# Down projection: one half unit moved two places later, and the splits of activations issued two units ahead from the eighth unit on

**Profiler page.** One profiled execution on the slowest core, in us unless ns is written; L12 is line 12 of the kernel. 1 busy time (PEld: TensorE's weight loads), 2 busy tenths in 40 slices (PEclk: granted clock), 3 DMA queues, 4 the chain that ended last, 5 costly groups with the idle time before them and its releaser, 6 DMA issues.

```text
span 619.2 us, 9966 instructions
## 1 busy us (share of the span) xinstructions
PE 606.9 (98%) x3710; PEld 532.1 (86%) x3710; DVE 473.9 (77%) x678; ACT 365.0 (59%) x571; POOL 143.9 (23%) x145
## 2 busy tenths in 40 slices
PE   8999999999999999999999999999999999899996
PEld 8888778778787877889989999999999988688885
DVE  3657548656855885978975598888999898999886
ACT  5558338536743853773844566666667655766661
POOL 4313103111310302312021222222222223422213
PEclk9999999999999999999999999999999999899999
DMA  9834223322422254681477988998899879996933
GB/s 275 241 105 127 80 69 103 102 67 68 135 68 68 102 193 157 190 242 35 103 168 145 179 169 163 218 185 177 151 224 192 174 145 180 165 223 168 238 93 136
DMA packets 87785, 93.27 MB, mean 151 GB/s; under 512 B 3049, under 2 KB 72345, under 8 KB 87746
## 3 DMA queue, kind: packets, MB, share of 16 engines
q0 software_dynamic: 26352, 35.15, 33.7%
q1 hardware_dynamic: 61394, 57.59, 29.3%
HBM read 90.62 MB, written 2.12 MB: 150 GB/s over the span
## 4 chain that ended last, share of the span: by engine, by line
PE 84%; DVE 8%; POOL 2%; issue 2%; ACT 2%; DMA 1%; DVEq 0%; SPq 0%; POOLq 0%; ACTq 0%
PE bank L694 75%; PE bank L774 1%; PE bank L836 1%; DVE ws L1940 1%; PE bank L705 1%; DMA gains<-in_norm_mix_pre_dram 1%; POOL grstd L622 1%; PE bank L825 1%; DVE xs L1648 1%; PE bank L765 1%; PE bank L764 1%; POOL work L626 1%; PE bank L815 1%; PE bank L814 1%; DVE work L1818 1%
## 5 line engine op out<-in xcount | busy, mean ns | idle before, releaser
L694 PE MATMUL bank<-hT,ws 128*128 128x256 f32 (+1 forms) x1656 | 295.3, 332 | 0.7 <-DVE work L1626 0.6
L694 PEld LDWEIGHTS bank<-hT,ws 128*128 128x128 f32 x1656 | 245.8, 190 | 28.2 <-issue 2.5
L694 PE MATMUL bank<-yT,ws 128*128 128x256 f32 x864 | 106.8, 283 | 0.0
L694 PEld LDWEIGHTS bank<-yT,ws 128*128 128x128 f32 x864 | 105.2, 192 | 0.2
L694 PE MATMUL bank<-ws,yT 128*128 128x512 f32 x366 | 88.0, 396 | 2.3 <-DVE yT L1916 2.3
L694 PEld LDWEIGHTS bank<-ws,yT 128*128 128x128 f32 x366 | 68.9, 191 | 17.0 <-issue 3.1
L1367 ACT ACTIVATE ws<-raw 128x1024 fp32r<-128x1024 f32 x46 | 48.7, 1059 | 46.1 <-PE bank L694 46.1
L1824 DVE TENSOR_TENSOR ws<-raw,ws 128x1024 fp32r<-128x1024 f32 x46 | 56.1, 1220 | 15.2 <-ACT ws L1367 15.2
L1528 DVE TENSOR_TENSOR ws<-raw,ws 128x1024 fp32r<-128x1024 f32 x47 | 57.5, 1224 | 5.8 <-ACT ws L1105 5.4
L669 POOL DMA_DIRECT2D raw<-in_w_up_dram x27 | 34.7, 1284 | 108.1 <-DVE ws L1824 103.6
L1105 ACT ACTIVATE ws<-raw 128x1024 fp32r<-128x1024 f32 x48 | 50.7, 1058 | 14.8 <-PE bank L694 10.8
(11 more groups left out here) (174 smaller groups left out, 793.5 us busy)
## 6 DMA issues: line engine op xcount, KB each, us to landing
raw<-in_w_in_dram SPq DMA_DIRECT2D x28, 512.0 KB, 4.1
raw<-in_w_up_dram POOLq DMA_DIRECT2D x27, 512.0 KB, 6.5
raw<-in_w_up_dram SPq DMA_DIRECT2D x23, 512.0 KB, 5.9
raw<-in_w_out_dram SPq DMA_DIRECT2D x16, 512.0 KB, 3.3
late<-in_w_up_dram SPq DMA_DIRECT2D x12, 512.0 KB, 6.0
raw<-in_w_down_dram POOLq DMA_DIRECT2D x12, 512.0 KB, 7.0
late<-in_w_up_dram POOLq DMA_DIRECT2D x9, 512.0 KB, 6.2
raw<-in_w_down_dram SPq DMA_DIRECT2D x9, 512.0 KB, 4.5
```

Of the source, the lines that this page charges most:

```text
L694: return nc.tensor.matmul(dst, st, mv, start=start, stop=stop, skip_group_check=onto)
```

**Starting point.**

| what | before |
|---|---|
| median time (3 runs) | 620.61 us |
| profiled execution, span | 619.2 us |
| TensorE matmul busy (L694) | 606.9 us, 98% |
| VectorE busy, whole span | 473.9 us, 77% |
| VectorE busy in 540 to 580 us, per 10 us | 9.83, 9.82, 9.97, 10.00 us |
| ws<-raw,ws low part of weights, L1940 | 1083 ns mean of 28; 1.22 us when full |
| full low part of a share (L1916), full sum after it (L1922, L1926, L1930) | 0.69 us, 0.69 us |
| raw<-in_w_down_dram from GpSimd, issue to landing | 512.0 KB, 7.0 us |
| GpSimd (POOL) raw L677 waiting for DVE ws L1940, 490 to 620 us | 34.3 us, 14 times |
| DMA busy share in 530 to 540 and 540 to 550 us | 0.99, 1.06 |

**Reference program.**

```python
def reference(x, ..., w_up, conv_w, conv_b, w_down, norm_ffn_post):
    ...
        h = rmsnorm(x, norm_ffn_pre[l])
        u = jnp.einsum('bsd,df->bsf', h, w_up[l])
        up = jnp.pad(u, ((0, 0), (CONV_WIDTH - 1, 0), (0, 0)))
        u = conv_b[l] + sum(conv_w[l, j] * up[:, j:j + S] for j in range(CONV_WIDTH))
        a, b = jnp.split(u, 2, axis=-1)
        f = jax.nn.gelu(a, approximate=True) * b
        y = jnp.einsum('bsf,fd->bsd', f, w_down[l])
        x = x + rmsnorm(y, norm_ffn_post[l])
    return x
```

**Change tried.** Unit (1, 5), the half unit of product 1, goes from place 9 to place 11, behind (5, 3) and (6, 1). The shares of activations issued with units 8 to 13 now reach two units ahead, where they reached none; with units 14 to 16 it is two where it was one. From unit 17 on nothing differs.

```diff
 COUPLES = 6
-DOWN_UNITS = [(1, 0), (1, 1), (1, 2), (5, 0), (1, 3), (5, 1), (6, 0), (1, 4), (5, 2), (1, 5), (5, 3),
-              (6, 1), (5, 4), (6, 2), (5, 5), (6, 3), (4, 0), (6, 4), (4, 1), (6, 5), (4, 2), (4, 3),
+DOWN_UNITS = [(1, 0), (1, 1), (1, 2), (5, 0), (1, 3), (5, 1), (6, 0), (1, 4), (5, 2), (5, 3), (6, 1),
+              (1, 5), (5, 4), (6, 2), (5, 5), (6, 3), (4, 0), (6, 4), (4, 1), (6, 5), (4, 2), (4, 3),
...
     def upto(k):
-        return min(9 if k < 10 else k + min(max(k - 11, 0) // 3, 6), len(DOWN_UNITS))
+        return min(9 if k < 8 else k + min(max((k - 11) // 3, 2), 6), len(DOWN_UNITS))
 
     return range(upto(n - 1), upto(n))
```

**After the run.** About level: a run takes 0.4% more time than it did.

The changed kernel takes 623.42 us (median of 7 runs, 622.2 to 624.03) against 620.42 us for the kernel before (7 runs, 619.97 to 621.31). The medians differ by 3.0 us. The ratio is 1.004, 95% interval 1.0028 to 1.0052, which is 2.5 us, from 1.7 to 3.2. The profiled execution has a span of 621.4 us against 619.2.

What follows compares the result with a forecast made beforehand. It took TensorE as nearly always busy and VectorE as full. Of 3.8 us at stake, 1.7 remained at unit 16 and at most 1.15 to 1.7 passed unit 23; with late transfers, likeliest gain 0.8: 619.8 us, range 618.7 to 621.7.

Steps and rivals of the forecast that it cites:

- What was at stake: Down projection, TensorE: 2.33 us wait after unit 8 plus about 1.5 us from the low clock, 3.8 us in all.
- Short waits for weights in place of the long one: TensorE waits 0.6 us at unit 10, 0.2 at 11, 1.1 at 12, clock not lowered; 1.7 us gain remains at unit 16.
- The ceiling at unit 23: VectorE ends unit 23's low weights at 566.05 us, so at most 1.15 us of gain passes, 1.7 without its idle moment.
- The late transfers: Transfer for (5, 5) waits for unit 11, holding up (6, 3) and (4, 0): 1 to 1.5 us late in some cases.
- the other side: Strongest way to a slower kernel: late transfers and a falling clock take back 3 us, 622.1 us; chance of slower 0.16.

**Why the prediction was wrong.**

The forecast was 619.8 us, a gain of 0.8 us, with 618.7 to 621.7 as range and 0.55 on no change. Measured were 623.42 us against 620.42.

**The main cause.** The half unit (1, 5) was put two places later, and the accumulating transfer for (5, 5) may only be issued once the low weights of (1, 5) are made. GpSimd issues these transfers strictly in its program order, so it stood still for 9.31 us (from 530 to 536 us the DMA share was 0.04, against 1.03 before) with the transfers for (6, 3) and (4, 0) ready behind the blocked one. They landed late, ScalarE waited 9.6 us for transfers in total, VectorE, which had no time to spare, stood idle for 3.05 us, and TensorE started unit 25 2.20 us later than before. Both halves of the change lengthen the hold: with the order of units alone GpSimd stood still for 7.43 us, and the shares moved ahead put its end 2.2 us later, because VectorE makes them before the low weights that GpSimd waits for. With the order of units alone the kernel took 622.3 us against 621.06, and in its trace TensorE needed no longer from unit 16 to unit 25 than before (21.75 us against 21.76), where the changed kernel needed 24.80; with the shares alone it took 620.36 us. With such a hold alone put into the kernel before it took 623.73 us, against 621.06 in 33 further executions of the kernel before (ratio 1.0042). With only the two ready transfers let past in the changed kernel it took 619.15 us against the same 621.06 (ratio 0.997). The Trainium skill, page "DMA: Bandwidth & Descriptors", section "Anatomy of one DMA — SWDGE (gpsimd) path", says that a transfer's semaphore wait is made on the issuing sequencer before dispatch and not by the DMA engines. The trace agrees: GpSimd was idle for 9.31 us, and the transfer engines moved 7 GB/s from 530 to 536 us.

**What was at stake: right, the part for the clock less certain than stated.** The wait of 2.33 us at unit 9 and the low clock after it (72 matmuls in 17.85 us instead of 16.4) were to go, 3.8 us together. In the changed kernel both are gone, with the granted clock at 1.00, the 2.4 GHz level, from 530 to 536 us. But with the shares moved and the order of units kept, the same wait of 2.34 us was followed by full speed in the profiled execution, 72 matmuls in 16.41 us. So the 1.5 us for the clock do not follow from a wait of that length alone.

**Short waits for weights in place of the long one: right.** Forecast were 0.6 us at unit 10, 0.2 at unit 11 and 1.1 at unit 12, leaving 1.7 us of gain at unit 16. Measured were 0.60 us at unit 10 and 0.80 at unit 12. At unit 11 the timeline of TensorE names no wait, but its weight loads waited 0.29 us there for VectorE, so this small one came too. With the two transfers let past, unit 16 started at 547.44 instead of 549.42 us, of which 0.22 us was already there at unit 4 (515.23 against 515.45): a gain of 1.76 us. In the changed kernel as it stands it was 0.75 us by the same count (548.58, less 0.09 at unit 4), as weights were late already: VectorE had waited 0.64 us ahead of those of unit 15.

**The ceiling at unit 23: right.** No more than 1.15 to 1.7 us of gain was to pass, as VectorE cannot end that unit's low weights earlier. With the two transfers let past, TensorE waited there 0.20 us and started at 565.49 instead of 567.2 us, 1.5 us earlier when the 0.22 us of unit 4 are taken off, and the kernel gained 1.5 us by the spans of the profiled executions (617.7 against 619.2) and 1.9 us by the medians, 0.3%.

**The late transfers: named, but their sum far too small.** This is the step that failed. The forecast had the transfer for (5, 5) waiting for unit 11 and holding up those for (6, 3) and (4, 0), but put them "1 to 1.5 us late for VectorE in part of the cases", and took only some 0.3 to 0.9 us of gain off for it. For the three named transfers the size was about right: ScalarE waited 1.69, 1.37 and 0.78 us for them, and VectorE 0.64 and 0.78 us for the last two. But the sum stopped at these three. ScalarE waited for five more, 9.6 us in total, and VectorE 1.08 and 0.55 us more, for units 20 and 21; from unit 16 to unit 25 TensorE took 3.04 us longer. The whole price is what letting the two transfers past gave back: 4.3 us between the medians (623.42 and 619.15 us).

Two things were left out of the sum. First, the landing time of 7.0 us came from transfers issued singly or in pairs; here five went out within about 6 us, and the median of the seven full ones onto `raw` issued between 520 and 560 us was 10.6 us. Second, the hole in the transfers was not made up soon: the transfer engines were full after it (shares of 1.03 to 1.12 from 540 to 564 us) and nearly full before in the same stretch. With 1.0 MB not moved, and about 200 GB/s in the windows after it, some 5 us of transfer time were missing, by estimate, and at 560.00 us, 24 us after the hold, ScalarE still waited 1.60 us for a transfer.

The forecast's price for the other side, 622.1 us, rested on these late transfers together with the clock falling again. The transfers did come late; the clock stayed at 1.00 in every window from 500 to 572 us. Even so it was 1.3 us short.

**What to carry to other kernels.**

When a unit is moved in a schedule, follow what its completion releases, and then what stands behind that in the same in-order issuing queue. The order of issue need not be the order of use: transfers whose own waits are over should stand ahead of one that is going to wait, which here turned a loss of 0.4% into a gain of 0.3%. Where the transfer engines and the engine that feeds TensorE are both nearly full, a hole in the transfers reaches far behind the ones that were held, and a landing time read from spaced transfers is no price for a burst. Whether it costs anything depends on the slack that TensorE's own lateness leaves: here a hold of 7.43 us cost TensorE nothing behind unit 16 in the trace, and one of 9.31 us, with TensorE arriving earlier, cost it 3.04 us.

**What the runs showed of the hardware.**

- After a wait of TensorE of the same length at the same place the granted clock does not always fall. From 532 to 536 us it was 0.67 after a wait of 2.33 us in the kernel before (0.50, the 1.2 GHz level, from 531.5 to 534 us), 0.57 after 2.34 us with the transfer held in that kernel, and 1.00 after 2.34 us with the shares alone moved.
- Accumulating transfers of 512 KB from GpSimd onto `raw`, issued between 520 and 560 us, landed 7.0 us after issue (median of seven) when issued singly or in pairs. In the changed kernel, where five transfers went out within about 6 us and the DMA share was 1.03 to 1.12 afterwards, the median of seven was 10.6 us.
